# Rotating the shared key part of the latent keys on GpSimd instead of VectorE

## The edit

VectorE's weighting and rotation of the shared key part (`kro`) become a GpSimd function, `turn_key_rope`. `kro` gets three slots and a temporary `kw`. GpSimd does the first four tiles ahead of its loop; in the loop it does tile t ahead of its wait for the queries of tile t. VectorE waits for `kro_done` ahead of its reciprocal.

```diff
-        kro = sb("k_kro", [P, ROPE])
+        kw = sb("k_kw", [P, ROPE])
+        kro = sb("k_kro", [P, NB, ROPE])
...
             def _(pool):
                 nc.gpsimd.memset(keys.v[:, :, :, :], 1.0)
                 nc.gpsimd.memset(eps[:, :], EPS).then_inc(ready, 1)
+                tt = nc.gpsimd.tensor_tensor
+
+                def turn_key_rope(t):
+
+                    b = t % NB
+                    pool.wait_ge(tile_in[b], each * (t // NB + 1))
+                    if t >= NB:
+                        pool.wait_ge(norm_done, t - NB + 1)
+                    cos, sin = rope[:, b, 0:HALF], rope[:, b, HALF:ROPE]
+                    tt(kw[:, :], krope[:, b, :], norm_wt[:, 1, HD:MLA_D], ALU.mult).then_inc(kro_step, 1)
+                    pool.wait_ge(kro_step, 2 * t + 1)
+                    x1, x2 = kw[:, 0:HALF], kw[:, HALF:ROPE]
+                    for i, (u, v) in enumerate(((x1, cos), (x2, sin), (x2, cos), (x1, sin))):
+                        last = tt(kr[:, i, :], u, v, ALU.mult)
+                    last.then_inc(kro_step, 1)
+                    pool.wait_ge(kro_step, 2 * t + 2)
+                    tt(kro[:, b, 0:HALF], kr[:, 0, :], kr[:, 1, :], ALU.subtract)
+                    tt(kro[:, b, HALF:ROPE], kr[:, 2, :], kr[:, 3, :], ALU.add).then_inc(kro_done, 1)
+
+                pool.wait_ge(const_in, 16 * 6)
+                for t in tiles[:NB + 1]:
+                    turn_key_rope(t)
                 for t in tiles[2:]:
 
+                    if t > 3:
+                        turn_key_rope(t)
                     pool.wait_ge(q_moved, t - 1)
                     pool.dma_start(d["mla_q"].rearrange("(h e) n -> e h n", e=MLA_D)[:, :, row_of(t):row_of(t) + P],
                                    qT[:, t % 2, :, :]).then_inc(qT_out[t % 2], 16)
...
-                    nc.vector.tensor_tensor(kro[:, :], krope[:, b, :], norm_wt[:, 1, HD:MLA_D], ALU.mult)
                     kt, qt = k_tok[:, b, :, :], q_tok[:, b, :, :]
...
-                    rotate(kro[:, 0:HALF], kro[:, HALF:ROPE], kro[:, 0:HALF], kro[:, HALF:ROPE],
-                           [kr[:, i, :] for i in range(4)], cos, sin)
...
                     dve.wait_ge(root_done, t + 1)
+                    dve.wait_ge(kro_done, t + 1)
                     nc.vector.reciprocal(sums[:, b, 2, 0:12], sums[:, b, 1, 0:12])
...
-                    nc.vector.tensor_tensor(kt[:, :, HD:MLA_D], kro[:, :].unsqueeze(1).broadcast_to([P, H, ROPE]),
+                    nc.vector.tensor_tensor(kt[:, :, HD:MLA_D], kro[:, b, :].unsqueeze(1).broadcast_to([P, H, ROPE]),
                                             rk.broadcast_to([P, H, ROPE]), ALU.mult)
```

More of the change, by code:

```diff
@@ L1876, in phase_latent_keys @@
             core.sem(f"k_{n}") for n in ("kv_done", "q_done", "k_read", "v_done", "q_read", "sq_done", "sum_done", "root_done"))
-        norm_done, turn_done, k_moved, q_moved = (core.sem(f"k_{n}") for n in ("norm_done", "turn_done", "k_moved", "q_moved"))
+        norm_done, turn_done, k_moved, q_moved, kro_step, kro_done = (
+            core.sem(f"k_{n}") for n in ("norm_done", "turn_done", "k_moved", "q_moved", "kro_step", "kro_done"))
         each = 4 * 16
```

## The computation

```python
def axial_rope(x):                      # x1, x2: the two halves of the 32 dimensions
    ...
    return jnp.concatenate([x1 * cos - x2 * sin, x2 * cos + x1 * sin], -1)

def mla_q(cq, l, P, rope):
    q = heads(rms_norm(cq, P['mla_cq_norm'][l]) @ P['mla_w_uq'][l], N_MLA)
    q = rms_norm(q, P['mla_q_norm'][l])
    ...                                 # rope: q[..., 64:] is rotated

def mla_kv(ckv_n, krope, l, P, rope):
    k_nope = heads(ckv_n @ P['mla_w_uk'][l], N_MLA)
    k_r = jnp.broadcast_to(krope[:, :, None, :], (B, T, N_MLA, MLA_ROPE))
    k = rms_norm(jnp.concatenate([k_nope, k_r], -1), P['mla_k_norm'][l])
    ...                                 # rope: k[..., 64:] is rotated
    v = heads(ckv_n @ P['mla_w_uv'][l], N_MLA)
```

## The kernel as it stood

| what | value |
|---|---|
| time, median of 3 | 6272.78 us |
| the profiled execution's own time | 6244.82 us |
| span of the profiled execution | 6243.4 us |
| busy in the span: TensorE / VectorE / ScalarE / GpSimd | 89% / 50% / 30% / 13% |
| busy of 120 us, 2020 to 2140 (latent keys, first layer, and the start of the next phase): TensorE / VectorE / ScalarE / GpSimd | 85.39 / 90.80 / 73.09 / 12.91 us |
| granted TensorE clock in that stretch | 0.91 of full speed |

### Its profile

One profiled execution on the slowest core, in us unless ns is written; L12 is line 12 of the kernel. 1 busy time (PEld: TensorE's weight loads), 2 busy tenths in 40 slices (PEclk: granted clock), 3 DMA queues, 4 the chain that ended last, 5 costly groups with the idle time before them and its releaser, 6 DMA issues. The chain is left out here.

```text
span 6243.4 us, 153672 instructions
## 1 busy us (share of the span) xinstructions
PE 5548.6 (89%) x66428; PEld 3421.0 (55%) x66428; DVE 3091.6 (50%) x7020; ACT 1888.7 (30%) x4296; POOL 804.5 (13%) x896
## 2 busy tenths in 40 slices
PE   5999996898798699997989999959898987999979
PEld 1444443888666455554434444448886654555544
DVE  0233333444475677775312333344445675777733
ACT  0111111333255544442111111123333553444411
POOL 0000000444240000000000000023342300000000
PEclk9999997999899899998999999979999998999999
DMA  7311112222311200002441111132222121000043
GB/s 245 111 53 51 50 50 70 88 77 82 99 41 40 66 12 12 13 13 87 148 144 49 50 50 50 47 91 90 77 73 78 56 62 29 13 14 12 11 151 114
DMA packets 336940, 416.38 MB, mean 67 GB/s; under 512 B 103958, under 2 KB 263958, under 8 KB 335246
## 3 DMA queue, kind: packets, MB, share of 16 engines
q1 hardware_dynamic: 317360, 332.27, 16.5%
q0 software_dynamic: 18864, 74.33, 3.6%
q10 hardware_dynamic: 48, 0.05, 0.0%
HBM read 263.23 MB, written 143.33 MB: 65 GB/s over the span
## 5 line engine op out<-in xcount | busy, mean ns | idle before, releaser
L585 PE MATMUL a_ps_p<-a_w,a_hT 128*128 128x512 f32 (+1 forms) x3808 | 1604.5, 582 | 0.6 <-DVE a_hT L439 0.6
L585 PEld LDWEIGHTS a_ps_p<-a_w,a_hT 128*128 128x128 f32 x3808 | 720.6, 190 | 846.7 <-issue 819.5
L2238 PE MATMUL t_ps_s<-l_kT_all,t_qT 96*32 96x288 f32 x12288 | 884.8, 413 | 15.0 <-DMA t_qT<-mla_q 15.0
L2180 DVE CUSTOM_DVE_ANT_0 t_raw<-t_ps_s,t_zero 128x576 f32<-128x576 f32 x768 | 566.4, 737 | 320.7 <-PE t_ps_s L2238 307.7
L2158 ACT ACTIVATE t_raw<-t_raw,t_top 128x576 f32<-128x576 f32 x768 | 586.0, 764 | 16.8 <-issue 1.4
L2196 DVE STREAM_TRANSPOSE t_probsT<-t_raw 128x576 f32<-128x576 f32 x768 | 587.8, 766 | 0.1
L397 ACT ACTIVATE a_proj<-a_ps_p 128x512 f32<-128x512 f32 (+1 forms) x238 | 139.4, 586 | 1320.0 <-PE a_ps_p L585 1313.5
L2238 PEld LDWEIGHTS t_ps_s<-l_kT_all,t_qT 96*32 96x32 f32 x12288 | 334.2, 109 | 284.4 <-issue 50.6
L2536 PE MATMUL e_ps_y<-e_w,e_mT 128*128 128x512 f32 x1088 | 477.6, 597 | 13.1 <-DMA e_w<-w_out 13.1
L2264 PE MATMUL t_ps_o<-t_probsT,l_v_all 128*64 128x128 f32 x6912 | 418.9, 275 | 77.7 <-DVE t_out L2206 77.7
L2264 PEld LDWEIGHTS t_ps_o<-t_probsT,l_v_all 128*64 128x64 f32 x6912 | 376.2, 137 | 167.4 <-DVE t_probsT L2196 122.8
(11 more groups left out here) (299 smaller groups left out, 8175.3 us busy)
## 6 DMA issues: line engine op xcount, KB each, us to landing
s_feat<-conv_rwkv SPq DMA_DIRECT2D x68, 704.0 KB, 5.1
m_w<-w_mod SPq DMA_DIRECT2D x12, 2048.0 KB, 8.0
a_w<-w_in SPq DMA_DIRECT2D x12, 2048.0 KB, 18.6
conv_rwkv<-a_cv SPq DMA_DIRECT2D x34, 640.0 KB, 2.9
feat_attn<-a_fT SPq DMA_DIRECT2D x34, 576.0 KB, 3.4
a_x<-stream SPq DMA_DIRECT2D x34, 512.0 KB, 3.8
e_x<-stream POOLq DMA_DIRECT2D x34, 512.0 KB, 6.2
e_mix<-mix_tok SPq DMA_DIRECT2D x34, 512.0 KB, 5.6
```

The source lines that it names most:

```text
L585: mm = nc.tensor.matmul(ps_p[c % 4][:, 0:hi - lo], hT[:, k, :], w[:, k, lo:hi], start=(k == 0), stop=(k == KD - 1))
L2180: nc.vector.tensor_tensor_reduce(raw[:, u % N_RAW, j, :, :], ps_s[:, n % SLOTS, :, 0:HALF * W], zero[:, :, :], -1.0, 3.0e38, ALU.add, ALU. ...
L2238: mm = nc.tensor.matmul(ps_s[rows, n % SLOTS, a, 0:HALF * W], qT[:, t % 2, 2 * hp + e, j * W:(j + 1) * W], kT[:, a * HALF:(a + 1) * HALF, ...
```

## Measured

The edit cost 1.3% of the run time.

The kernel with the change takes 6351.22 us (median of 4 runs, 6343.66 to 6360.52) where the kernel before, timed beside it, took 6269.52 us (median of 4 runs, 6262.04 to 6273.84): ratio 1.0131, 95% interval 1.0116 to 1.0147, 82 us slower. The prediction said 6348 us, range 6315 to 6395.

A forecast was written before the change was run, and what follows sets the result against it. The prediction took a closed chain through GpSimd's store and rotation to bound the latent-key stage: 8.28 us in place of 5.57 us a tile, 30 x 2.71 = 81 us, less up to 5 us, about 6348 us, range 6315 to 6395.

The forecast's parts named there:

- the closed chain: Latent-key stage, fifth tile on: transposes, queries moved, store, GpSimd's rotation, VectorE's reciprocal to tile end; 8.28 us in place of 5.57.
- the rotation: Chain term: seven GpSimd operations on 16 or 32 columns, with two waits on itself, about 2.0 us by estimate.
- The lower clock: TensorE, idle longer in each tile, might be granted the lower clock; more than 6348 us possible, no size given.
- A third term: First four tiles of each layer, rotations done ahead: they give back up to 5 us.
- VectorE sets the pace: Latent-key stage before the change: VectorE is the limit, ten tiles in 55.65 us, 5.57 us a tile.
- the gain without the closed chain: Rotation arrives before the reciprocal, VectorE's saving kept until TensorE sets the pace: about 20 us won, 6253 us; faster 0.04.
- what VectorE saves: Key rotation off VectorE in the latent-key stage: about 0.7 us a tile, at most some 27 us in two layers.

## Afterwards

### Why the prediction was right, and where it was not

**The main cause.** The change is 82 us slower (6351.22 against 6269.52 us) because GpSimd's program puts the rotation of tile t behind the store of tile t-1, and the store waits for TensorE's transposes of tile t-1, which wait for VectorE's end of that tile, while VectorE now waits for the rotation. So nothing of one tile overlaps with the next along that chain. With the rotation moved two tiles ahead in the same program, same instructions, same engines, the kernel took 6240.97 us, 0.9994 of the kernel before: the whole loss is the order. VectorE's 30 waits for GpSimd, 104.3 us in the trace of the change, are then gone: what is left ahead of the reciprocal is 26.4 us for ScalarE's root.

**It is not GpSimd's speed.** One 128x16 multiplication took 221 ns on GpSimd where VectorE took 170 ns, 1.3 times. The Trainium skill (GPSIMD Engine Reference, Engine selection) puts element-wise operations on VectorE and gives GpSimd about twice its time for two inputs; the trace agrees in direction, not in size. What the operations take is not what was paid for: with the rotation done twice, but two tiles ahead, the kernel took 6242.97 us, and with it done twice in the order of the change 6384.72 us. The length of an operation counts only in the order that closes the chain.

**The mechanism was right; that the total came so near is partly luck.** The prediction added up the closed chain to 8.28 us a tile. Undisturbed tiles take 7.79 us: of its terms only the rotation was off by more than 0.1 us, put at 2.0 us where it takes 1.57 us. Over 30 tiles the chain was put 15 us too long. But half of the tiles take 8.8 to 9.0 us. In most of these TensorE was granted 0.81 of full speed, against 1.00 in short tiles, and its products ended too late for the transposes, 1.04 us in the tile that was followed. In the last two tiles of each layer no products are left; TensorE stood idle for more than 6 us, and six transposes took 1.52 us in place of 0.86 us. The mean is 8.34 us. The lower clock, which the prediction named as a possible extra, is 30 x 0.55 = 16 us, so the two errors nearly cancel. The Trainium skill (Trainium Architecture — The Big Picture, What this means for kernel authors) says that TensorE runs at 1.2 or 2.4 GHz depending on recent activity; the trace agrees, with 1.00 and 0.81 in neighbouring tiles of the same work. Why one tile fell and its neighbour, with waits as long, did not stays open.

A third term did not come true: the first four tiles of each layer, whose rotations are done ahead, were to give back up to 5 us. Up to the second store of a layer the kernel after took 46.71 and 45.73 us, the kernel before 43.43 and 43.57 us, so 5 us more. That the change causes this is not shown, since with the rotation done twice in the same order the same start took 43.69 and 45.82 us.

**That VectorE sets the pace was half the truth.** The prediction took VectorE as the limit of the stage before the change and put the gain without the closed chain at about 20 us, until TensorE would bind. Its estimate of what VectorE saves, 0.7 us a tile, was right: with four slots the pace was 5.52 us with the rotation on VectorE and 4.81 us without it. With the chain open, and three slots, the gain was 4 us by the medians (6240.97 against 6244.95 us), inside the noise. A second chain of nearly the same length held the pace: with three slots a load waits until VectorE is done with an earlier tile, and load, products, squares, root and normalising took 11.31 us for two tiles, 5.66 us each. With four slots and the rotation on VectorE the stage ran at 5.52 us a tile and the kernel took 0.9981 of the kernel before; with four slots and the rotation two tiles ahead it took 0.9945 of it, and the stage 27.5 us less in the two layers. So VectorE and the loads bound together, and taking work off one of them alone moves little.

**TensorE binds later than was thought.** The 5.06 us between two starts of TensorE's products in the kernel before (2065.10 and 2070.16 us), read as its floor for the experiments, held waits; with four slots it passed tiles in 4.81 us. Its floor is not far below: from group to group, without a wait, the five groups of a tile took 0.65, 0.65, 2.10, 0.66 and 0.65 us, which makes 4.7 us by estimate (2.10 and 0.66 us from the kernel before, 2060.34 to 2063.10 us; the others with four slots).

**What stays open.** The wait alone, with the rotation left on VectorE, cost 23 us; how the remainder of the 82 us divides between the store's 0.77 us, the rotation's 1.57 us and the slack that each takes up was not separated. With four slots alone the timed gain of 12 us exceeds the 3 us that the stage shows. What makes TensorE's clock fall in one tile and not in the next was not found.

### What to carry to other kernels

Work that is handed to another engine starts when that engine's program reaches it, not when its inputs are there: slots for three tiles of lead are worth nothing if the instruction stands behind a wait for the tile before, so follow each wait ahead of it back and see whether the loop closes on its own consumer. Before taking work off the engine that looks like the limit, look for a second chain of the same length, such as a load that waits for a slot; where two bind together, both must be opened.

### What the runs showed of the hardware

- TensorE's granted clock fell inside a stage in which the engine works in every tile. In the change tiles at 1.00 and at 0.81 stood side by side, with waits of about 1.5 to 2.2 us in both; behind waits of more than 6 us, at the end of the layer, the tiles were at 0.62 and 0.61. With the doubled rotation the mean over 14 tiles was 0.79, and six transposes took 1.51 us in place of 0.86 us behind a wait of 3.43 us.
- VectorE and GpSimd can lengthen each other's operations. With the rotation two tiles ahead, GpSimd's 128x16 multiplication took 267 ns in the mean, against 221 ns where VectorE stood waiting, and VectorE's 128x96 multiplications with the angles 268 ns against 251 ns before. VectorE's larger reduction stayed at 742 against 743 ns. The Trainium skill (SBUF — State Buffer, Who interferes with whom) says that a two-input VectorE operation contends with GpSimd's reads and that a reduction does not. The rows agree, four slots included: there the same four multiplications ran beside a reduction and took 0.76 us, as long as beside an idle VectorE, and the 128x32 one ahead of them ran beside a two-input 128x576 operation and took 0.59 us in place of 0.26 us. Not every pair shows it: VectorE's two-input 128x192 operation took 349 ns beside the multiplications and 352 ns before.
- A store issued by GpSimd occupies it: the next operation began 0.77 us after the store had begun. But a count that its queue raised right behind the store let VectorE start 0.10 us after the store had begun.
